# The eighth chunk of a 31-tap convolution, moved from TensorE products with diagonal matrices to VectorE steps

**Trace summary.** The page is one execution under the profiler, slowest core; times in us unless marked ns, Lnnn a source line. Parts: engine busy times, 40 slices in busy tenths (PEclk is TensorE's granted clock), DMA queues, the critical chain, the costliest instruction groups (busy, mean ns, idle before and its releaser), DMA issues. The chain is left out here.

```text
span 1372.4 us, 22480 instructions
## 1 busy us (share of the span) xinstructions
PE 1307.6 (95%) x7927; PEld 1053.2 (77%) x7927; DVE 860.4 (63%) x1469; ACT 726.3 (53%) x1231; POOL 585.5 (43%) x252
## 2 busy tenths in 40 slices
PE   7989998898999999999997998999999999999997
PEld 6868887787787887877666776776888877788885
DVE  1566456537788898888479799985777763211112
ACT  5564565536676776767663244574433434544443
POOL 5867594250000000000587476945100017687875
PEclk9999999899999999999998999999999999999999
DMA  6645463148699999997475465633200006455552
GB/s 215 199 140 154 123 196 111 53 144 277 214 369 316 307 327 327 321 310 250 139 220 152 123 172 166 190 104 109 64 2 2 17 15 202 145 183 176 183 184 92
DMA packets 128508, 239.97 MB, mean 175 GB/s; under 512 B 16428, under 2 KB 23470, under 8 KB 128420
## 3 DMA queue, kind: packets, MB, share of 16 engines
q1 hardware_dynamic: 116656, 227.12, 52.1%
q10 hardware_dynamic: 11765, 11.67, 3.2%
HBM read 234.57 MB, written 1.05 MB: 172 GB/s over the span
## 5 line engine op out<-in xcount | busy, mean ns | idle before, releaser
L306 POOL TENSOR_TENSOR wlo<-raw,whi 128x1024 fp32r<-128x1024 f32 (+1 forms) x232 | 574.6, 2503 | 630.8 <-ACT whi L301 626.6
L301 ACT ACTIVATE whi<-raw 128x1024 fp32r<-128x1024 f32 (+1 forms) x300 | 308.3, 1052 | 216.8 <-PE bank L330 137.3
L326 PE MATMUL bank<-whi,t0h 128*128 128x512 f32 (+1 forms) x552 | 226.6, 411 | 7.8 <-ACT whi L301 6.1
L327 PE MATMUL bank<-whi,t0l 128*128 128x512 f32 (+1 forms) x552 | 220.8, 400 | 0.0
L330 PE MATMUL bank<-wlo,t0h 128*128 128x512 f32 (+1 forms) x552 | 151.5, 396 | 1.3 <-POOL wlo L306 1.3
L326 PEld LDWEIGHTS bank<-whi,t0h 128*128 128x128 f32 x552 | 106.7, 193 | 37.3 <-ACT whi L301 8.3
L330 PEld LDWEIGHTS bank<-wlo,t0h 128*128 128x128 f32 x552 | 105.2, 191 | 26.1 <-POOL wlo L306 2.1
L327 PEld LDWEIGHTS bank<-whi,t0l 128*128 128x128 f32 x552 | 106.7, 193 | 23.6 <-issue 1.2
L306 DVE TENSOR_TENSOR wlo<-work,whi 128x1024 fp32r<-128x1024 f32 x96 | 113.0, 1218 | 7.6 <-ACT whi L301 7.6
L1652 PE MATMUL bank<-whi,t0h 128*128 128x512 f32 x256 | 106.6, 417 | 0.3 <-issue 0.3
L1653 PE MATMUL bank<-whi,t0l 128*128 128x512 f32 x256 | 102.0, 398 | 0.0
(11 more groups left out here) (523 smaller groups left out, 2553.1 us busy)
## 6 DMA issues: line engine op xcount, KB each, us to landing
raw<-in_w_in SPq DMA_DIRECT2D x96, 512.0 KB, 3.7
raw<-in_w_ff SPq DMA_DIRECT2D x64, 512.0 KB, 3.7
work<-in_w_exp_down SPq DMA_DIRECT2D x68, 256.0 KB, 6.2
work<-in_w_exp_gate SPq DMA_DIRECT2D x62, 256.0 KB, 5.8
work<-in_w_exp_up SPq DMA_DIRECT2D x62, 256.0 KB, 7.1
raw<-in_w_exp_down SPq DMA_DIRECT2D x60, 256.0 KB, 5.7
raw<-in_w_in SPq DMA_DIRECT2D x20, 464.0 KB, 4.2
raw<-in_w_exp_gate SPq DMA_DIRECT2D x34, 256.0 KB, 6.0
```

Source lines behind the costliest of these rows:

```text
L301: nc.scalar.activation(whi[:, s, 0:width], raw_of(n)[:, 0:width], ACT.Copy).then_inc(hi_ready, 1)
L306: ins = (nc.vector if split_by_vector(n) else nc.gpsimd).tensor_tensor(wlo[:, s, 0:width], raw_of(n)[:, 0:width], whi[:, s, 0:width].bitca ...
L326: nc.tensor.matmul(dst[t][:, 0:width], hi[:, k, r], wh[:, kk, :], start=k == 0 and not begun, stop=False)
L327: nc.tensor.matmul(dst[t][:, 0:width], lo[:, k, r], wh[:, kk, :], start=False, stop=False)
```

**Old kernel.**

| what | before |
| --- | --- |
| time, median of 3 runs | 1375.57 us (1373.28 to 1376.37) |
| the profiled execution's own time | 1374.15 us |
| its span in the profile | 1372.4 us |
| TensorE (PE) busy | 1307.6 us (95%) |
| VectorE (DVE) busy | 860.4 us (63%) |
| ScalarE (ACT) busy | 726.3 us (53%) |
| GpSimd (POOL) busy | 585.5 us (43%) |
| mean granted TensorE clock | 0.979 of full speed |

**Task.**

```python
def second_block(x, ...):
    h = _rmsnorm(x, norm_mix_g[l])
    proj = h @ w_in[l]                       # 256 tokens, 1024 -> 7168 columns
    rkv, glu_in, gate_logits = ...           # 3072, 2048 and 2048 columns
    rkv = rkv + (_token_shift(rkv) - rkv) * mu_rkv[l]
    a_out = _rwkv7_mixer(h, r, k, v, ...)
    c_out = _conformer_conv_mixer(glu_in, conv_w[l], conv_b[l], conv_ln_g[l], conv_ln_b[l])
    merged = gates[:, :, 0] * (a_out @ w_rwkv_proj[l]) + gates[:, :, 1] * (c_out @ w_conv_proj[l])
    x = x + merged @ w_out[l]
    ...                                      # feed-forward, final norm

def _conformer_conv_mixer(glu_in, conv_w, conv_b, ln_g, ln_b):
    u = glu_in[..., :1024] * jax.nn.sigmoid(glu_in[..., 1024:])
    # depthwise, causal, 31 taps: each channel has its own 31 weights
    u = lax.conv_general_dilated(u, conv_w[:, None, :], window_strides=(1,), padding=((30, 0),),
        dimension_numbers=('NWC', 'WIO', 'NWC'), feature_group_count=1024) + conv_b
    u = _layernorm(u, ln_g, ln_b)
    return jax.nn.silu(u)
```

**Change tried.** The second set of VectorE's convolution becomes four chunks wide and takes the eighth chunk in. TensorE's 31 products with diagonal matrices go, and so do ScalarE's 31 diagonal matrices, its bias step, and the three semaphores that joined them. The transposes now wait for eight chunks of VectorE. The time mixing's own arithmetic is unchanged; its first step on VectorE no longer waits for the buffer of the diagonal matrices.

```diff
--- before.py
+++ after.py
@@ -2089,7 +2089,7 @@
         TILES2 = [6, 8, 7, 9] + list(range(6)) + list(range(10, 14))
         RKV2, GATES2 = 4, 10
 
-        CONV_SETS = ((0, 1, 2, 3), (4, 5, 6))
+        CONV_SETS = ((0, 1, 2, 3), (4, 5, 6, 7))
         CONV_FIRST, CONV_NEXT = (12, 8, 4), 6
 
         def sp_in2(sp):
@@ -2217,11 +2217,6 @@
             for t in range(NT):
                 mm = nc.tensor.matmul(bank[4][:, t * P:(t + 1) * P], con("centred"), decay[:, t, 0:P], start=True, stop=True)
             mm.then_inc(cs_done, 1)
-            for w in range(W2):
-                pe.wait_ge(diag_made, w + 1)
-                mm = nc.tensor.matmul(bank[5][:, 0:SEQ], tap_diag[:, w, :], uT[:, K2 - 1, w:w + SEQ], start=w == 0,
-                                      stop=w == W2 - 1)
-            mm.then_inc(chunk_made, 1)
             pe_conv_back(pe)
             tile(12)
             pe_conv(pe)
@@ -2294,11 +2289,6 @@
                         act.wait_ge(*lora_done.at(2 * (p - 5) + h + 1))
                         nc.scalar.activation((decay, gain_a)[j][:, t, 512 * h:512 * h + 512], bank[4 + h][:, :],
                                              ACT.Sigmoid).then_inc(lora_ready.sem, 1)
-                if 8 <= p < 12:
-
-                    for w in range(8 * (p - 8), min(8 * (p - 7), W2)):
-                        nc.scalar.activation(tap_diag[:, w, :], ident, ACT.Copy,
-                                             scale=taps2[:, w * K2 + K2 - 1:w * K2 + K2]).then_inc(diag_made, 1)
                 if p == 9:
                     act.wait_ge(*state_decay_done.at(1))
                     nc.scalar.activation(sdec, bank[4][:, 0:KC], ACT.Exp, scale=-S_DECAY).then_inc(state_decay_ready.sem, 1)
@@ -2308,9 +2298,6 @@
                     cs = bank[4][:, 0:2 * P].rearrange("p (t s) -> p t s", t=NT)
                     nc.scalar.activation(FIRST[0], cs, ACT.Exp, scale=-S_DECAY).then_inc(pexp.sem, 1)
                     nc.scalar.activation(FIRST[2], cs, ACT.Exp, scale=S_DECAY).then_inc(pexp.sem, 1)
-                    act.wait_ge(chunk_made, 1)
-                    nc.scalar.activation(cvT[:, K2 - 1, :], bank[5][:, 0:SEQ], ACT.Identity,
-                                         bias=taps2[:, 248 + K2 - 1:248 + K2]).then_inc(chunk_done, 1)
                     act.wait_ge(pdiff, 1)
                     nc.scalar.activation(FIRST[1], FIRST[1], ACT.Exp, scale=-S_DECAY).then_inc(pexp.sem, 1)
                     act.wait_ge(row_used, GATES2 - RKV2)
@@ -2430,13 +2417,10 @@
 
         S_DECAY = math.exp(-0.5)
         sdec = tiny(16, KC)
-        tap_diag = carve(6384, W2, P)
-        diag_made, chunk_made, chunk_done = (sem(s) for s in ("diag_made", "chunk_made", "chunk_done"))
 
 
         def pe_conv_back(pe):
-            pe.wait_ge(*conv2_done.at(K2 - 1))
-            pe.wait_ge(chunk_done, 1)
+            pe.wait_ge(*conv2_done.at(K2))
             pe.wait_ge(pdiff, 1)
             pe.wait_ge(*taps2_ready.at(1))
             for t in range(NT):
@@ -2507,7 +2491,6 @@
 
             kk = carve(8432, NT, D)
             dve.wait_ge(shift_done, GATES2 - RKV2)
-            dve.wait_ge(chunk_made, 1)
             order.step(nc.vector.tensor_tensor(kk, rkv[:, :, D:2 * D], kk_row.unsqueeze(1).to_broadcast([P, NT, D]),
                                                ALU.mult))
             order.mark(nc.vector.tensor_tensor(kk, kk, kk, ALU.mult))
```

**Estimate beforehand.** VectorE was taken as the limit, TensorE's branch level with it: 13.1 us of added operations plus 1.5 us of clock, less about 0.6 us, made 1375.6 + 14.0 = 1389.6 us, 8 times in 10 between 1385.5 and 1392.5.

**After the run.** Run time went up by 0.61%.

| what | before | after |
| --- | --- | --- |
| time, median of 11 runs | 1375.57 us (1371.13 to 1378.04) | 1384.21 us (1378.44 to 1388.03) |
| ratio | | 1.0061, 95% interval 1.0044 to 1.0079 |
| the profiled execution's own time | 1374.15 us | 1385.63 us |
| its span | 1372.4 us | 1383.8 us |
| TensorE (PE) busy | 1307.6 us | 1298.6 us |

The kernel is 8.6 us slower (0.6%), not 14.0 us; the interval of the ratio lies above 1, so the loss is clear of noise. VectorE's busy time grew by only 1.7 us although 31 operations were added.

What follows compares the result with a forecast made beforehand.

Steps and rivals of the forecast that it cites:

- That part of the prediction, with its sign: Before the transposes: TensorE's saved 13.55 us becomes waiting, some 27 us of standing still; chance of slower 0.94.
- all 13.1 us: VectorE's convolution: 31 added operations of 0.42 us meet no idle time, so 13.1 us pass to the kernel's end.
- the strongest way for the kernel not to get slower: VectorE's token shift: ten operations get about 1.3 us shorter each, paying back 13 us, leaving 1376 us; same time: chance 0.03.
- 0.6 us off: End of VectorE's convolution: about 0.6 us less because the last steps run while GpSimd has less to do.
- 1.5 us for products at half clock after the wait: TensorE after 27 us of standing still: passes again 0.43 us apart before 0.24 us, costing some 1.5 us.

**Why the prediction was right in direction and wrong in size.**

**Main cause.** The change makes the kernel 8.6 us slower because the limit in this stretch is VectorE, whose end sets when TensorE's transposes of the convolution can start. The 31 added operations take 12.2 us there; VectorE's token-shift operations beside them got 4.6 us shorter, so its stretch grew by 7.6 us (80.8 to 88.4). The 13.55 us taken off TensorE became waiting (20.3 us idle), and the wait cost some more through TensorE's clock. With TensorE's 31 products left out and nothing put in their place, the kernel took 1374.14 us against 1375.32 for the kernel before beside it (ratio 0.9992, 0.9975 to 1.0010): what was taken off TensorE was worth nothing that the runs can tell from noise. That part of the prediction, with its sign, was right. The size was not: 14.0 us were forecast and 8.6 us measured, and 1384.21 us lie below the forecast range.

**The step that failed: VectorE's other work taken as fixed.** The prediction multiplied 31 operations by 0.42 us, found no idle time to take them up, and let all 13.1 us pass. The operations themselves cost 12.2 us (54.0 less 41.8 us), because a step of four operations takes less for each than a step of three: six steps took 10.06 us against 7.71, that is 0.39 us for each added operation. But VectorE's token-shift operations got shorter at the same time: the 12 of tiles 6 to 9 took 37.4 us before and 32.8 us after, 4.6 us given back. Each such operation took 1.23 us alone; when GpSimd was splitting weights at the time, the first of the three in a tile took 2.0 to 3.5 us and the other two 3.3 us each. With GpSimd's splits of tiles 8 to 12 cut from 1024 to 64 columns, all 12 took 1.22 or 1.23 us and the convolution ended at 884.4 us instead of 901.7. The convolution operations run beside the splits undisturbed, 10.06 us for 24 with and without them. So a longer convolution covers more of GpSimd's work, and fewer shift operations meet it. That last sentence is my reading and was not tested; what is shown is that the gain stays when the same steps are dealt out in another order (32.3 us) and when ScalarE's work is put back (31.9 us), so neither the order nor ScalarE made it. Its size depends on luck as well: with TensorE's 31 products left out, and VectorE's work as before the change, the same 12 operations took 35.4 us and not 37.4, because one of them began just before a split and not just after it. Page "SBUF — State Buffer" of the Trainium skill, section "SBUF: two separate sides", says that VectorE and GpSimd share one pair of ports under an exclusive lock, which a VectorE operation with two SBUF inputs needs when GpSimd reads SBUF, and that the loser blocks. The trace agrees: the shift has two SBUF inputs and goes from 1.23 to 3.3 us, while the convolution, which has one of its two tensors in PSUM, stays at 0.42 us.

The prediction had named shorter shift operations as the strongest way for the kernel not to get slower, priced at the full 13 us, and thought it unlikely. They were real, at about a third of that. The prediction did take 0.6 us off, because the last convolution steps run while GpSimd has less to do. No row gave that number, and it was taken off the wrong operations: the last 28 of those that add up in PSUM took 11.85 us, and 11.86 us with the splits cut.

**The clock: right mechanism, size open to chance.** The forecast counted 1.5 us for products at half clock after the wait. In the profiled execution the stretch from the transposes to the end of TensorE's next tile took 20.59 us instead of 15.13, at a granted clock of 0.72 instead of 1.00, so 5.46 us. That this is the clock and not a hidden wait was shown by filling TensorE's wait with 44 unused products: clock 1.00, stretch 15.12 us. But the amount differs from execution to execution. After waits of 10 to 20 us, three other traces showed 2.0, 2.0 and 5.7 us; filling the wait gained 2.2 us by the medians (1381.74 against 1384.21, each less its own before), with overlapping intervals. Nor does every slow stretch follow a wait: one tile later, behind 16 transposes and four one-row products without idle time, the products came 0.43 us apart for about 3 us in five of the eight traces, the kernel before among them, and that cost 1.5 us each time. The slow passes come 0.43 us apart, the fast ones 0.24 us: the two levels are 1.2 and 2.4 GHz. Page "TensorE: Matmul & The Clock Gate" of the Trainium skill, section "What's actually happening", has the idle array at half clock until activity releases it, and says that the number of slow products varies from run to run; after the wait the traces agree, with their 2.0 to 5.7 us, while the slow stretch one tile later began without idle time.

**The sum for the profiled pair.** 12.2 us of added operations, less 4.6 us of shorter shifts, less 1.3 us because the stretch happened to begin earlier in that execution (813.3 against 814.6 us), less 0.2 us at the hand-over, is 6.1 us, the later start of the transposes. With 5.5 us of clock that is 11.6 us, and the spans differ by 11.4. The 1.3 us are luck of this pair: the changed kernel was that much ahead before its convolution began. Without them VectorE's part is 7.4 us. With the wait filled the timed kernel was 6.4 us slower, between 3.6 and 7.8 us by its interval, which agrees. The 8.6 us of the timed runs then leave little for the clock, the lower end of 2.0 to 5.7 us at most. The forecast's two errors go opposite ways: in the profiled pair 7.0 us too much on VectorE (13.1 against 6.1) are partly hidden by 4.0 us too little on the clock (1.5 against 5.5).

**Open.** How the clock's cost is spread over the timed runs is known only roughly, for only one trace of each kernel exists. The other runs list a mean granted clock for the whole execution: with the same steps dealt out in another order, four took 1381.1 to 1382.3 us at 0.971 to 0.975, and two took 1387.9 and 1388.4 us at 0.968 and 0.967. That fits a cost that differs from execution to execution, but does not say in which stretch it arises. And the amount given back by the shift operations (4.6 to 5.5 us in four traces with the wider set, against the one trace of the kernel before, 2.6 to 3.5 us against the one with 35.4 us) was not derived from GpSimd's schedule.

**What to carry to other kernels.**

Before moving work to an engine that is full, ask of every other operation in that stretch whether its length is its own: a group whose operations take either 1.2 or 3.3 us, as the token shift here, has waiting inside, and its time moved between 31.9 and 37.4 us with what ran beside it. Work that TensorE was spared while another engine set the end was worth nothing here, and the wait that took its place could cost its clock: with GpSimd's splits cut, the changed kernel started its transposes 3.2 us before the kernel before and lost just that to the slow clock. When the price of the lower clock matters, read it from several traces.

**What the runs showed of the hardware that I had not expected.**

An operation of VectorE with two SBUF inputs (128x1024 float32) took 1.23 us alone and 3.3 us beside GpSimd's splitting of weights, while 24 convolution operations, with one of their two tensors in PSUM, took 10.06 us beside it and without it. The lower clock could last shorter or longer after the same idle time: after a wait of 20 us the full clock came back within the four gate-bias products in one trace (2.29 us for them) and only within the tile behind them in another (3.78 us).
